# Layer 1's attention: score and value products alternated by halves of the queries

### What is the reference?

```python
def attn_core(q, k, v, scale):          # q, k: 16 heads of 96; v: 16 heads of 64
    s = jnp.einsum('bqhd,bkhd->bhqk', q.astype(F32), k.astype(F32)) * scale
    p = jax.nn.softmax(s, axis=-1)
    return jnp.einsum('bhqk,bkhe->bqhe', p, v.astype(F32)).astype(v.dtype)
...
    k_all = jnp.concatenate([k_c, k_l], axis=1)
    v_all = jnp.concatenate([v_c, v_l], axis=1)
    o_l = sweep_query_blocks(lambda qi, kk, vv: attn_core(qi, kk, vv, scale), q_l, k_all, v_all)
    out_l = o_l.reshape(b, n, MLA_HEADS * MLA_V) @ w_out
```

### Which lines change?

In TensorE's program for one step, the value product of a query half follows the score product of the same half and its unit of `aux`, and units past the first all go with the second half. Nothing else is changed: the instructions, the buffers, the semaphores and the programs of the other engines are as before.

```diff
                     for x in range(2):
                         if kk < KS - 1:
                             scores(h, par, kk + 1, x)
                         elif more:
                             scores(h + 1, 1 - par, 0, x)
-                        for u in units[x:x + 1]:
+                        for u in (units[:1], units[1:])[x]:
                             aux(h + 1, 1 - par, u)
-                    value(h, par, kk, 0)
-                    for u in units[2:]:
-                        aux(h + 1, 1 - par, u)
-                    value(h, par, kk, 1)
+                        value(h, par, kk, x)
```

### What does the profiler show before the change?

How to read it: one execution, slowest core, us unless ns; L and a number is a source line. 1 busy time by engine, 2 the same in 40 slices (tenths; PEclk the granted TensorE clock), 3 DMA queues, 4 the chain that set the end, 5 groups by cost and what they waited for, 6 DMA issues and landing times. The chain is left out here.

```text
span 3278.7 us, 43742 instructions
## 1 busy us (share of the span) xinstructions
PE 3099.6 (95%) x14814; PEld 2551.2 (78%) x14814; DVE 1862.8 (57%) x2502; ACT 1004.6 (31%) x1761; POOL 1890.4 (58%) x1700
## 2 busy tenths in 40 slices
PE   7997998999999999999898979999998999999999
PEld 6776776788888888888776757777776778888887
DVE  5584655555444444444535557777766765445454
ACT  4322665140000000000233447676772321010110
POOL 4683766552222222222442358888888688888884
PEclk9998998999999999999998979999999999999999
DMA  6366322422121122222122441111114111111112
GB/s 234 116 198 190 78 57 95 141 65 74 61 62 59 59 63 64 64 64 64 45 87 82 145 147 44 47 41 40 47 26 138 58 58 51 52 51 58 48 48 83
DMA packets 123537, 262.52 MB, mean 80 GB/s; under 512 B 35184, under 2 KB 66160, under 8 KB 123312
## 3 DMA queue, kind: packets, MB, share of 16 engines
q1 hardware_dynamic: 110256, 217.76, 21.4%
q10 hardware_dynamic: 13184, 43.52, 4.6%
HBM read 217.60 MB, written 43.58 MB: 80 GB/s over the span
## 5 line engine op out<-in xcount | busy, mean ns | idle before, releaser
L1533 POOL TENSOR_TENSOR a_pl<-a_p,a_ph 128x512 fp32r<-128x512 f32 x320 | 451.2, 1430 | 101.8 <-ACT a_p L1478 97.0
L2470 DVE SCALAR_TENSOR_TENSOR residual<-ps,mod,residual 128x512 f32<-128x512 f32 (+1 forms) x440 | 302.7, 696 | 308.7 <-PE ps L164 308.6
L128 POOL TENSOR_TENSOR small<-ident 128x1 f32<-128x1 f32 x108 | 41.9, 388 | 703.7 <-PE ps L164 408.4
L164 PE MATMUL ps<-mixed_hi,l_whi 128*128 128x512 f32 (+1 forms) x1200 | 426.4, 355 | 5.9 <-PE ps L164 3.9
L164 PE MATMUL ps<-mixed_lo,l_whi 128*128 128x512 f32 (+1 forms) x1200 | 425.5, 355 | 0.0
L164 PE MATMUL ps<-mixed_hi,l_wlo 128*128 128x512 f32 (+1 forms) x1200 | 425.2, 354 | 0.0
L164 PE MATMUL ps<-hidden,l_whi 128*128 128x512 f32 (+1 forms) x1056 | 284.1, 357 | 6.3 <-POOL l_wlo L139 5.1
L164 PE MATMUL ps<-a_q,a_k 97*128 97x512 f32 x960 | 273.8, 398 | 1.2 <-POOL a_q L1552 1.2
L164 PEld LDWEIGHTS ps<-mixed_hi,l_whi 128*128 128x128 f32 x1200 | 227.3, 189 | 39.9 <-issue 8.0
L164 PEld LDWEIGHTS ps<-mixed_lo,l_whi 128*128 128x128 f32 x1200 | 227.4, 189 | 31.6
L164 PEld LDWEIGHTS ps<-mixed_hi,l_wlo 128*128 128x128 f32 x1200 | 227.1, 189 | 31.8
(11 more groups left out here) (355 smaller groups left out, 7416.7 us busy)
## 6 DMA issues: line engine op xcount, KB each, us to landing
l_raw<-in_w_ffn SPq DMA_DIRECT2D x66, 512.0 KB, 3.6
raw<-in_w_ffn SPq DMA_DIRECT2D x66, 512.0 KB, 3.7
l_vraw<-in_mod_t ACTq DMA_DIRECT2D x48, 512.0 KB, 3.7
f_vraw<-in_mod_t ACTq DMA_DIRECT2D x24, 512.0 KB, 4.1
a_k<-scratch_k SPq DMA_DIRECT2D x32, 320.0 KB, 7.9
f_raw<-in_w_in SPq DMA_DIRECT2D x16, 512.0 KB, 5.4
l_raw<-in_w_out SPq DMA_DIRECT2D x16, 512.0 KB, 3.7
raw<-in_w_out SPq DMA_DIRECT2D x16, 512.0 KB, 4.4
```

The costliest lines, as they stand in the source:

```text
L128: e.nc.gpsimd.tensor_tensor(e.spare[:, 0:1], e.ident[:, 0:1], e.ident[:, 0:1], ALU.mult)
L164: last = nc.tensor.matmul(out, a, b, start=at == 0, stop=at == n - 1)
L1533: nc.gpsimd.tensor_tensor(pl[:, kk % 2, c], p[:, kk % 2, c], ph[:, kk % 2, c].bitcast(F32), ALU.subtract).then_inc(s["pl"], 1)
L2470: last = nc.vector.scalar_tensor_tensor(h[:, m, a:a + w], e.ps[:, o:o + w], e.mod[:, g, c:c + 1], h[:, m, a:a + w], ALU.mult, ALU.add)
```

### What were the times without the change?

| what | us |
|---|---|
| time, median of 3 (lowest to highest) | 3283.87 (3281.3 to 3289.83) |
| profiled execution: its own time | 3280.49 |
| profiled execution: its span | 3278.7 |
| first and last start of an exponential `a_ph` of this attention | 1928.0, 2477.5 |
| two heads, from 2141 to 2210: length | 69.00 |
| the same: TensorE busy | 67.75 |
| the same: GpSimd, VectorE, ScalarE busy | 56.70, 51.59, 48.29 |
| the same: granted TensorE clock | 1.00 |

### What was expected?

TensorE, busy 67.75 of 69 us, was taken to bound the stage; 15 x (0.69 + 0.35 + 0.1) + 1 = 18 us of loss, cut a little for overlapping gaps, gave 3300 us, range 3288 to 3314.

### What happened to the run time?

New time over old: 1.0047, so close to no change.

The time went from 3281.3 us to 3296.22 us, medians of 7 runs each (3278.07 to 3289.83 before, 3293.77 to 3301.5 after): a ratio of 1.0047, with a 95% interval of 1.0037 to 1.0057, or about 15 us. The profiled execution took 3293.77 us, its span is 3292.0 us.

What follows compares the result with a forecast made beforehand.

Steps and rivals of the forecast that it cites:

- The sum: Whole kernel: 15 x (0.69 + 0.35 + 0.1) + 1 = 18 us lost, cut a little where gaps overlap, giving 3300 us.
- The head's end: VectorE's chain from unit 21 to unit 0: unit 21 stands 0.69 us later, so 15 heads each lose about 0.69 us.
- Step 3: Units 9 and 10 become neighbours; unit 10's reduction on VectorE starts some 0.35 us later, delaying unit 13 in each head.
- held as much longer: Unit 13, already waiting behind VectorE's 2.16 us of low queries, waits the same some 0.35 us more.
- The low parts: Values come four products after their scores began, not six; step 9 and last head turn tight, perhaps 0.1 us a step.
- The way to the other side: Evenly spaced exponentials free GpSimd, removing value products' waits at head boundaries, about 12 us of TensorE gaps: 3273 us; faster 0.06.
- there are few: On TensorE, the waits for GpSimd's low parts that could be won are few.

### Why was the prediction right, and where its terms were not?

The main cause: the matmuls and the clock are the same, but in the alternating order a product that consumes something stands nearer, in TensorE's fixed program, to the one that produces it, and the time between no longer covers the work of the other engines. A head went from 34.61 to 35.61 us; by the lateness of TensorE's matmuls (how much later they start than in an unbroken row) that is 0.40 us in which the next head's first scores wait for the row that VectorE copies from unit 21, 0.29 more in which unit 13 (in step 4) waits for VectorE, and 0.43 more of value products' waits, less 0.16 elsewhere. Heads 1 to 14 lost 15.1 us together and the last one 1.42, which are the 16.5 us by which the attention grew; the whole grew by 15. The alternation of the products by itself, with the units in their old places, already cost 10.2 us in the attention (1.0039 of the time before), the units' new places by themselves 4.6 us (1.0015). The two come to 14.9 of the 16.5 us, but not wait by wait: the alternation alone takes unit 13's wait away and makes the value products wait far more.

- **The sum, 18 us cut to 16, so 3300 us.** Measured 3296.22 us, 15 us over the runs of before: direction, size and range held. What it rested on held as well: TensorE bounds the stage and can only gain or lose gaps, since its granted clock stayed 1.00 and its instructions the same.

- **The head's end: unit 21 comes 0.69 us later, so each of 15 heads loses about 0.69 us at unit 0.** The chain was right, its size and place were not. Unit 0 waits 0.57 us as before; 0.40 us is lost earlier, at the next head's first scores, whose distance from unit 21 fell from two value products to one, which the prediction had not looked at. From unit 21 to unit 0 went 5.95 us before and 5.83 after, with one product of 0.69 us fewer between, so the waits there grew by about 0.57. And less than half of the 0.57 could be had back: with unit 21 put back behind the second product the first scores stopped waiting, but value products waited more, and a head regained 0.25 us, the attention 2.2 us in all.

- **Step 3: units 9 and 10 become neighbours, so unit 13 is held 0.35 us longer.** Unit 13's wait grew by 0.29 us, from 0.39 to 0.68, but that the size came out near was luck. The step that failed is "held as much longer", with VectorE's low queries taken as a fixed 2.16 us. These low queries, behind which the maximum stands that unit 13 waits for, did start 0.36 us later after unit 10, 1.40 us instead of 1.04. But GpSimd decides when they end: in every run in which they began during one of its subtractions they ended 1.08 us after that subtraction, whether begun 0.20 or 0.56 us into it. With the units in their new places and the products in their old order they also began 0.36 us later, ended as early as before, and unit 13 waited 0.38 us. In the change the subtraction in their way ends 2.42 us after unit 10 and not 2.12, because the products alternate, and this is the 0.29. The neighbours matter in another way: with them apart in the alternating order, VectorE begins before GpSimd's subtraction, the low queries take 1.21 us and not 2.09, and unit 13's wait vanishes whole, with the 0.39 that it had before the change. That brought back 10.8 us in the attention, where the term put 5.

- **The low parts: step 9 and the last head turn tight, "perhaps 0.1 us a step".** This term was too small. The last head, which has no units, lost 1.42 us where 1 was given. But the alternation alone lost 0.63 us a head, not 0.1: the lateness of value products, which waited for GpSimd's low parts, rose from 0.33 to 1.39 us a head. The 3.4 us from scores to low part that the prediction used holds where GpSimd is free. At a head's end VectorE's copies hold it up, and four subtractions took 6.16 us there and not 4 x 1.29 = 5.2. In the change itself less of this shows, 0.76 us. One reason is that the wait for unit 21's row gives GpSimd time: with that wait taken away, the last value product of a head waited 0.28 us and not 0.13. Why the rest does not show stays open; with unit 13's wait taken away value products waited no more than in the change (0.73).

- **The way to the other side**, that even spacing of the exponentials frees GpSimd and the value products stop waiting, did not come: those waits grew. Nor were there 12 us to win: before the change value products started 0.33 us late in a head, some 5 us in all.

So the direction came from a sound mechanism, distances that no longer cover the chains, but that the total came out so near was in part luck: 15.6 of 18 us were put on the units' places, which alone cost 4.6, and 2.5 on the alternation, which alone cost 10.2.

A later theory, that most of the loss passes through GpSimd, fell as well. With GpSimd's subtractions halved (half of the low parts left as they were) the kernel before took 3261.95 us and the same with the change 3286.9: the change cost 25 us, more than with whole subtractions. Before the change, TensorE's starts were 1.45 us late in a head, nearly all of it from GpSimd and VectorE together, since it fell to 0.13. So the prediction's "there are few" waits for GpSimd to win holds of the direct ones alone, 0.33 us a head. The alternating order keeps 1.81, among it 0.39 for unit 21's row, which the halving did not change, and 0.83 for the last head's sums, which ScalarE must copy out before the new head's first values. What stays open is how the 16.5 us divide in the change itself: taking one wait away let another grow, so these runs give no price for each that would add up.

### What carries over to other kernels?

In a program order that one bound engine runs through, list for each consumer how much of that engine's work lies between it and its producer, and set it against the producer's chain on the other engines, at the ends of a loop too: an order that looks more even can shorten all those distances at once. A wait's length in the trace need not be what its removal brings (here 0.25 of 0.40 us in one place, the whole 0.68 in another), so price it by taking it away, with the other waits left in. Before reordering the bound engine, look at what holds up the helpers: halving the subtractions on GpSimd in the old order was worth 18 us and removed nearly all of TensorE's waits.

### What did the hardware show that was not expected?

VectorE's subtraction of 96 x 1024 took 1.21 us when it began before GpSimd's, and 1.80 to 2.16 when it began during one of 1.29 us. Its start did not count then: it ended 1.08 us after GpSimd's instruction, in six kernels (those with halved subtractions included), whether it began 0.20 or 0.56 us into it. A copy by VectorE of 96 x 512 took 1.51 us beside whole subtractions on GpSimd and 0.41 beside halved ones; GpSimd's own 128 x 512 subtraction ranged from 1.26 to 2.35 us. In the alternating order a start 0.36 us earlier after unit 10 was enough for VectorE to begin first, and moved 0.9 us of waiting from it to GpSimd.

The matmuls' pitch did not depend on what they alternate with: before the change the median from start to start was 0.226 us from scores to values, 0.229 from values to scores and 0.233 within the scores, and with the change 0.233 from values to scores.
